# Hybrid encoder trunk, two layers: four conv chunks' weights loaded in the NA stage, three buffers for the rest, C.B products placed per quarter of C, and layer 0's first weights asked for at once

## The chip, the cores and the metric

The kernel runs on the 8 cores of one Trainium2 chip. The batch has 8 sequences, each core computes one of them from end to end, and the cores exchange nothing. The metric is the device time of the slowest core in microseconds (us).

## The reference

For a sequence x of 2048 tokens of width 1024, two layers do the following.

```python
hdn = rmsnorm(x, norm_w[i])                      # 2048 x 1024
u   = hdn @ w_in[i]                              # 1024 x 6688: z | xBC | dt | diff qkvg | NA qkvg
y_ssd  = ssd_branch(z, xBC, dt)                  # width 1024
y_diff = differential_attention(diff qkvg)       # width 512, all 2048 keys
y_na   = neighbourhood_attention(NA qkvg)        # width 512, 8 x 16 window on a 32 x 64 grid
x = x + concat[y_ssd, y_diff, y_na] @ w_out[i]
```

In the SSD branch xBC (1536 columns: x 1024, B 256, C 256) goes through a depthwise convolution of 5 taps and SiLU. Then, in both directions, for chunks of 128 tokens:

```python
scores = einsum('bclhn,bcshn->bhcls', C, B) * decay      # inside a chunk
states = einsum('bclhn,bclhp->bchpn', B * decay, x)      # one state per chunk, carried on
y      = scores @ x + (C @ entering_state) * decay + d_skip * x
```

The products C.B inside a chunk (128 x 128 per chunk and group, 2 groups) are the same for all heads of a group; their diagonal is needed by itself, since the forward and the backward pass both hold it.

## The kernel before, in words

Five instruction streams (TensorE, ScalarE, VectorE, GpSimd, SyncE, called SP in the profile) are written out by hand, with semaphores between them. There is no planner. A `barrier` (line 382) between stages makes every engine wait for all five. The stages are:

1. **First norm** (`hdn_*`). SP loads 16 tiles of x (128 tokens x 1024, 512 KB each) into four buffers; tile tt waits until VectorE has used tile tt - 4. ScalarE squares, GpSimd makes the reciprocal root, VectorE scales, TensorE transposes, ScalarE copies into `hdnT`. GpSimd first sets five constants (`hdn_pool`, line 405), on which ScalarE waits before the first tile, and SP before two stores of zeros. When it has done its last tile, GpSimd asks for the first weights W (`load_qkvg`, line 470: four DMAs of 1024 KB each as bf16, cast from float32 on the way). After its x tiles SP loads the parameters of the differential attention, and VectorE makes the rotary tables of them (`diff_par_dve`, line 616) ahead of the barrier.
2. For each layer: **diff preparation** (q, k, v, gate of all tokens, `prep_*`), **differential attention**, **NA preparation**, **NA** (neighbourhood attention with the z projection between), **conv** (`cv_*`) and **mixing with output projection** (`mo_*`). The W of a following stage is loaded by GpSimd; the DMAs that cast are all on its queue.

The weights W of a preparation stage lie in `Wbuf` (128 x 16384 bf16), in four column blocks with one semaphore each, `w_qkvg`. In the NA stage, `Wbuf` holds z's two blocks in its upper half (`Wz`, loaded by `load_z` when the stage starts). In the conv stage the output projection's weights come into it: rows 8 to 15 of `Wo` by `load_out`, rows 0 to 7 scaled by ScalarE, one half row every sixth slot (`cv_ws`, line 1443).

**The conv stage** computes 12 chunks of 128 columns of xBC: B0, B1, eight of x, C0, C1 (`CONV`). A chunk has four projections of 512 tokens (`cv_proj`, line 1295: 8 matmuls each), which ScalarE copies into `pre`, and four quarters of convolution (`cv_conv`, line 1309), which is five matmuls with diagonal matrices `dg`. The order is one of slots T = 0 to 96, eight a chunk: while s = T mod 8 is below 4, TensorE projects a quarter of chunk n + 1, and from 4 on it convolves a quarter of chunk n. Chunk 0 is projected ahead of slot 0. All four engines walk through the same slots.

Chunk weights are 1024 x 128 columns, 256 KB each as bf16, and are loaded by GpSimd into two buffers `Wc` (`cv_load`, line 1288); the load of chunk n + 2 waits until chunk n is projected. Chunks 0 and 1 are asked for after the barrier, behind two loads of `rind` and four memsets of the halo (`cv_pool`, line 1260). GpSimd also scales the convolved x by the decays (`Xd`, line 1282).

From slot 34 on, each slot has a step of the carried state in both directions, 4 groups of 15 steps in 16 slots each: TensorE adds B.Xd into a PSUM bank (`cv_state_pe`, line 1339, matmul at 1352), ScalarE copies the state out (`cv_cast`, line 1440 of the profile), VectorE multiplies it by the decay (`cv_decay`, line 1499), and the next step's matmul waits for that. SP stores four states at a time (line 1544). The last group has slots 82 to 96.

The C.B products are 8 units r (`cv_G`, line 1357: four 128 x 128 matmuls each, at 1368): group g = r // 4, quarter r % 4. ScalarE copies a unit to bf16 (line 1455), and VectorE takes its diagonal by a multiplication with the identity (1508) and a sum (1511). Units 0 to 3 stand in slots 92 to 95, beside the convolution of chunk 11 (C1); units 4 to 7 stand after the last slot. Unit r waits until unit r - 2 has left its PSUM bank. Then VectorE computes two small coefficients (1531, 1535), and the stage ends.

Of the kernel before, what the change touches and what calls it, by code (L numbers as in the profile page):

```python
# [8 lines left out]
BF16 = mybir.dt.bfloat16  # L9
# [161 lines left out]
def place(c):  # L171
# [19 lines left out]
    c.Wbuf = A.alloc([128, 16384], BF16)  # L191
    c.W8 = c.Wbuf.rearrange("p (k c) -> p k c", c=2048)
    c.Wo = c.Wbuf.rearrange("p (k c) -> p k c", c=1024)
    c.Wz = [c.Wbuf[:, 3 * 4096:4 * 4096].rearrange("p (k c) -> p k c", c=512),
            c.Wbuf[:, 2 * 4096:3 * 4096].rearrange("p (k c) -> p k c", c=512)]
    m = A.mark()
# [91 lines left out]
    S.Btok = [A.alloc([128, NT, 128], BF16) for _ in range(2)]  # L288
    mc = A.mark()
    S.pre = [A.alloc([128, L + 4], BF16) for _ in range(2)]  # L290
    S.Wc = [A.alloc([128, 8, 128], BF16) for _ in range(2)]
    S.dg = [A.alloc([128, 5, 128], BF16) for _ in range(2)]
    S.xst = [A.alloc([128, NT, 128], F32) for _ in range(3)]
    S.Xd = [[A.alloc([128, 4, 256], BF16) for _ in range(4)] for _ in range(2)]
# [30 lines left out]
def signals(c, stack):  # L325
# [8 lines left out]
    c.w_qkvg = [sem("w_qkvg%d" % j) for j in range(4)]  # L334
    c.w_z = [sem("w_z%d" % g) for g in range(2)]
    c.w_o = [sem("w_o%d" % j) for j in range(4)]
    c.w_dt, c.w_c = sem("w_dt"), [sem("w_c%d" % b) for b in range(2)]

    c.h_x = [sem("h_x%d" % i) for i in range(4)]
    c.h_sq, c.h_rs, c.h_hb, c.h_tr, c.h_T = [sem("h_" + n) for n in ("sq", "rs", "hb", "tr", "T")]  # L340
# [148 lines left out]
def prep_pe(c, e, P, u):  # L489
    dec = u % 2 == 1  # L490
    for tt in range(NT + 2):
        T = u * NT + tt
        if tt < NT:
            for j in range(4):
                if tt == 0:
                    e.wait_ge(c.w_qkvg[j], 16 * (u + 1))
                if j == 0 and tt >= 2:
                    e.wait_ge(c.q_t, T - 1)
                if j == 2 and tt >= 1:
                    e.wait_ge(c.q_v, T)  # L500
                if j == 3 and tt >= 1:
                    e.wait_ge(c.q_g, T)
                out = qk_bank(c, tt)[:, j * 512:(j + 1) * 512] if j < 2 else c.bank(2 + j)
                for k in range(8):
                    t = e.matmul(out, c.hdnT[:, k, tt * 128:(tt + 1) * 128], c.W8[:, k, j * 512:(j + 1) * 512],  # L505
                                 start=(k == 0), stop=(k == 7))
                if j >= 1:
                    t.then_inc(c.q_mm, 1)
            if dec:
                dec_pe(c, e, u // 2, tt)  # L510
        if tt >= 2:
            p = tt - 2
# [712 lines left out]

CONV = [("B", 0, 8), ("B", 1, 9)] + [("x", j // 4, j) for j in range(8)] + [("C", 0, 10), ("C", 1, 11)]
NCH = len(CONV)
NUN = NCH + 1  # L1230
# [5 lines left out]
def conv_unit(n):  # L1236
    return n if n < 2 else n + 1
# [22 lines left out]
def cv_pool(c, e, l):  # L1260
    S = c.S
    for b in range(2):
        e.memset(S.pre[b][:, 0:2], 0.0).then_inc(c.c_halo, 1)
        e.memset(S.pre[b][:, L + 2:L + 4], 0.0).then_inc(c.c_halo, 1)
    cv_load(c, e, l, 0)
    cv_load(c, e, l, 1)
    for n in range(NCH):
        if n + 2 < NCH:
            cv_load(c, e, l, n + 2)
        if n == 1:  # L1270
            load_out(c, e, l, [2, 3])
        x = n - 3
        if 0 <= x < 8:

            e.wait_ge(c.c_ev, 4 * (l * NUN + conv_unit(x + 2) + 1))
            for j in range(4):
                for d in range(2):
                    q = j if d == 0 else 3 - j
                    if x >= 2:
                        e.wait_ge(c.b_mm[d], 4 * NST * l + (x // 2 - 1) * NST + min(4 * j + 4, NST))  # L1280
                    hd = 16 * d + 2 * x
                    e.tensor_tensor(out=S.Xd[d][j][:, :, (x % 2) * 128:(x % 2) * 128 + 128].rearrange("p t (h c) -> p t h c", c=64),  # L1282
                                    in0=S.xst[x % 3][:, 4 * q:4 * q + 4, :].rearrange("p t (h c) -> p t h c", c=64),
                                    in1=bc(S.cXd[:, 4 * q:4 * q + 4, hd:hd + 2].unsqueeze(3), [128, 4, 2, 64]),
                                    op=ALU.mult).then_inc(c.b_xd[d], 1)


def cv_load(c, e, l, n):
    if n >= 2:
        e.wait_ge(c.c_use, 4 * (l * NCH + n - 1))  # L1290
    c0 = C_XBC + CONV[n][2] * 128
    e.dma_start(out=c.S.Wc[n % 2], in_=c.w_in[l, :, c0:c0 + 128].rearrange("(k p) c -> p k c", p=128)).then_inc(c.w_c[n % 2], 16)


def cv_proj(c, e, l, n, tb, T):
    S = c.S
    if tb == 0:
        e.wait_ge(c.w_c[n % 2], 16 * (l * NCH // 2 + n // 2 + 1))
    q = 4 * (l * NCH + n) + tb
    if q >= 2:  # L1300
        e.wait_ge(c.c_pre, q - 1)
    for k in range(8):
        if k == 4:
            cv_state_pe(c, e, l, T)
        t = e.matmul(c.bank(tb % 2), S.Wc[n % 2][:, k, :], c.hdnT[:, k, tb * 512:(tb + 1) * 512], start=(k == 0), stop=(k == 7))  # L1305
    t.then_inc(c.c_use, 1)


# [45 lines left out]

def cv_G(c, e, l, r):
    S = c.S
    g = r // 4
    if r % 4 == 0:  # L1360
        e.wait_ge(c.c_ev, 4 * (l * NUN + conv_unit(10 + g) + 1))
    if r >= 2:
        e.wait_ge(c.g_id, 8 * l + r - 1)
    else:
# [7 lines left out]
def cv_pe(c, e, l):  # L1372
# [3 lines left out]
    for T in range(NSLOT):  # L1376
# [4 lines left out]
            cv_conv(c, e, l, n, s - 4, T)  # L1381
        else:
            cv_state_pe(c, e, l, T)
        if n < NCH and s >= 4:
            if n == NCH - 1:
                cv_G(c, e, l, s - 4)
        if T == 15:
            U = l * NUN + 2
            for i in range(4):
# [69 lines left out]
def cv_act(c, e, l):  # L1459
# [3 lines left out]
    for T in range(NSLOT):  # L1463
# [3 lines left out]
        if n < NCH and s < 4:  # L1467
            if n + 1 < NCH:
                cv_pre(c, e, l, n + 1, s)
        elif n < NCH:  # L1470
            cv_out(c, e, l, n, s - 4)
            if n == NCH - 1:
                cv_Gact(c, e, l, s - 4)
        if T == 15:
            U = l * NUN + 2
            for i in range(4):
                e.wait_ge(c.c_out, 4 * U + i + 1)
                e.activation(out=S.Btok[i // 2][:, (i % 2) * 8:(i % 2) * 8 + 8, :],
                             in_=c.bank(OUT[i]).bitcast(BF16).rearrange("p (j c) -> p j c", c=128), func=AF.Copy).then_inc(c.c_ev, 1)
        if T >= 4 and ws_at(T - 4) is not None:  # L1480
            cv_ws(c, e, l, ws_at(T - 4))
    for r in range(4, 8):
        cv_Gact(c, e, l, r)


def cv_dg(c, e, l, n):
# [28 lines left out]
def cv_dve(c, e, l):  # L1515
    S = c.S
    cv_dg(c, e, l, 0)
    for T in range(NSLOT):
# [2 lines left out]
            cv_decay(c, e, l, *step_at(T))  # L1521
        if s == 2 and n + 1 < NCH:
            cv_dg(c, e, l, n + 1)
        if n == NCH - 1 and s >= 4:
            cv_Gdve(c, e, l, s - 4)
    for r in range(4, 8):
        cv_Gdve(c, e, l, r)

    cf = S.coef.rearrange("p t (g h) -> p t g h", g=2)
    e.wait_ge(c.g_red, 8 * (l + 1))  # L1530
# [470 lines left out]

def program_pool(c, e):
    n = 1
    hdn_pool(c, e)
    load_qkvg(c, e, 0, C_DIFF)
    barrier(c, e, n)
    for l in range(NL):
        e.memset(c.D.V[:, :, :, 128:129], 1.0).then_inc(c.q_one, 1)
# [123 lines left out]
```

## Time and profile before

| what | value |
|---|---|
| median of 3 runs shown | 2558.99 us (2555.52 to 2724.82) |
| the profiled execution's own time | 2555.68 us |
| its span on the slowest core, core 0 | 2554.1 us |
| spans of the 8 cores | 2531.9 to 2554.1 us |
| mean granted TensorE clock, core 0 | 0.915 of full speed |
| busy: TensorE / VectorE / ScalarE / GpSimd | 81% / 53% / 59% / 38% of the span |
| DMA queues | q1 (asked for by SP) 195.16 MB; q0 (asked for by GpSimd) 32.64 MB |

A row of the timeline has the start of an instruction (or of a run of equal ones) in us from the span's start, how long it lasted, the engine, the line of the kernel, the operation, out<-in, and in brackets how long the engine sat idle before it and what ended that. PEld is TensorE's load of weights into the array, SPq and POOLq are the queues of SyncE and GpSimd. The DMA share is the mean busy share of 16 DMA engines; it can be over 1 where packets overlap. A wait at line 383 is a wait at the barrier. Times of the profile are the span's; the execution's own time lies 1.6 us above it.

### The profile page before, as it was taken

What the parts mean: (1) busy time and instruction counts of PE and PEld (TensorE: products, weight loads), DVE (VectorE), ACT (ScalarE), POOL (GpSimd) and SP (SyncE); (2) the same over time, 40 slices, a digit from 0 to 9 for tenths busy, and PEclk for the clock granted to TensorE, in tenths of its full rate; (3) what the DMA queues carried; (4) which work ended last, traced back from release to release, by engine and by line L of the source; (5) the groups of instructions that cost most, each with busy time, mean ns of one, the idle gap of its engine ahead of it and who ended that gap; (6) DMA issues with size and microseconds to landing.
All of it is one profiled execution on the core that took longest, in us unless ns stands there. A gap on an engine that the chain in (4) does not pass through costs nothing.

```text
span 2554.1 us, 50449 instructions; the slowest of 8 cores (2531.9 to 2554.1 us)
## 1 busy us (share of the span) xinstructions
PE 2067.5 (81%) x16194; PEld 1127.2 (44%) x16372; DVE 1365.5 (53%) x2042; ACT 1510.7 (59%) x2234; POOL 982.6 (38%) x911
## 2 busy tenths in 40 slices
PE   2686999798778698688838869997978776985998
PEld 1333666454444355334423336664535443552443
DVE  4353455466576214588824534444657770245885
ACT  5234999655565355657623359995545663555663
POOL 3585000155111135278816840002541111543774
PEclk9998999899688899879979989998987998997899
DMA  8202200000522366467651040000023325664784
GB/s 201 39 1 30 46 10 10 13 1 7 141 96 96 74 141 149 140 211 234 198 109 28 1 65 12 12 10 11 1 55 103 117 80 103 135 146 123 245 259 160
DMA packets 198191, 231.03 MB, mean 90 GB/s; under 512 B 42786, under 2 KB 152354, under 8 KB 195892
## 3 DMA queue, kind: packets, MB, share of 16 engines
q1 hardware_dynamic: 147412, 195.16, 24.7%
q0 software_dynamic: 50528, 32.64, 9.7%
q8 instruction: 143, 2.34, 0.4%
q14 instruction: 108, 0.88, 0.1%
HBM read 184.64 MB, written 75.76 MB: 102 GB/s over the span
## 4 chain that ended last, share of the span: by engine, by line
PE 51%; DVE 14%; issue 11%; POOL 9%; ACT 7%; DMA 4%; POOLq 2%; DVEq 1%; another core or an unknown queue 0%; ACTq 0%; SPq 0%
PE psall L683 10%; PE psall L505 8%; PE psall L1305 6%; PE psall L670 6%; POOL arena L602 5%; PE psall L1669 4%; PE psall L841 4%; PE psall L1333 3%; DVE arena L941 3%; POOL arena L592 3%; DMA arena<-w_in 2%; DVE arena L1788 2%; ACT arena L716 2%; PE psall L825 2%; POOLq L383 2%
## 5 line engine op out<-in xcount | busy, mean ns | idle before, releaser
L505 PE MATMUL psall<-arena 128*128 128x512 bf16 x1995 | 456.6, 385 | 112.3 <-DVE arena L554 37.2
L716 ACT ACTIVATE arena<-psall 128x1024 bf16<-128x1024 f32 x512 | 476.3, 1051 | 15.8 <-PE psall L670 15.0
L505 PEld LDWEIGHTS psall<-arena 128*128 128x128 bf16 x2048 | 199.1, 99 | 349.0 <-issue 127.0
L683 PE MATMUL psall<-arena 128*128 128x129 bf16 x4096 | 333.4, 223 | 9.6 <-DVE arena L743 4.9
L683 PEld LDWEIGHTS psall<-arena 128*128 128x128 bf16 x4096 | 236.3, 98 | 136.3 <-issue 131.7
L1669 PE MATMUL psall<-arena 128*128 128x512 bf16 x1008 | 241.4, 383 | 29.4 <-DVE arena L1756 24.2
L914 ACT ACTIVATE arena<-psall 128x640 f32<-128x640 f32 (+1 forms) x256 | 173.3, 679 | 139.2 <-DVE arena L941 88.0
L941 DVE TENSOR_TENSOR arena<-arena 128x640 bf16<-128x640 f32 (+1 forms) x256 | 220.8, 896 | 44.5 <-ACT arena L914 43.7
L602 POOL TENSOR_TENSOR arena<-arena 128x16 f32<-128x16 f32 x64 | 221.0, 3453 | 9.5
L531 ACT ACTIVATE arena<-psall 128x1024 f32<-128x1024 f32 x64 | 65.5, 1024 | 265.3 <-PE psall L505 265.2
L670 PE MATMUL psall<-arena 64*128 64x512 bf16 x1024 | 202.0, 388 | 6.9 <-ACT arena L716 3.9
L964 POOL TENSOR_TENSOR arena<-arena 128x256 bf16<-128x256 f32 x64 | 69.0, 1078 | 343.6 <-DVE arena L954 343.6
L1305 PE MATMUL psall<-arena 128*128 128x512 bf16 x748 | 178.0, 387 | 28.3 <-DMA arena<-w_in 27.2
L841 PE MATMUL psall<-arena 128*128 128x512 bf16 x460 | 154.7, 439 | 50.3 <-DVE arena L856 44.3
L724 POOL TENSOR_SCALAR arena<-arena 128x4 f32<-128x4 f32 x32 | 15.7, 491 | 450.2 <-DVE arena L761 450.2
L1282 POOL TENSOR_TENSOR arena<-arena 128x512 bf16<-128x512 f32 x128 | 132.3, 1061 | 121.8 <-ACT arena L1422 68.0
L1499 DVE TENSOR_TENSOR psall<-psall,arena 128x256 f32<-128x256 f32 x224 | 86.6, 427 | 164.3 <-ACT arena L1440 163.7
L825 PE MATMUL psall<-arena 64*128 64x128 bf16 x1216 | 128.9, 242 | 45.3 <-ACT arena L914 42.7
L554 DVE TENSOR_TENSOR arena<-psall,arena 128x1024 f32<-128x1024 f32 x64 | 78.3, 1224 | 158.6 <-POOL arena L602 158.6
L1669 PEld LDWEIGHTS psall<-arena 128*128 128x128 bf16 x1024 | 97.0, 98 | 138.8 <-issue 40.8
L743 DVE COPY arena<-psall 128x387 f32<-128x387 f32 (+1 forms) x96 | 43.5, 508 | 170.3 <-PE psall L683 170.3
L1305 PEld LDWEIGHTS psall<-arena 128*128 128x128 bf16 x768 | 75.1, 99 | 107.3 <-issue 34.7
(197 smaller groups left out, 3556.1 us busy)
## 6 DMA issues: line engine op xcount, KB each, us to landing
arena<-x SPq DMA_DIRECT2D x48, 512.0 KB, 5.8
arena<-na_tab SPq DMA_DIRECT2D x16, 1344.0 KB, 6.8
arena<-w_in POOLq DMA_DIRECT2D x20, 1024.0 KB, 22.4
sz_d<-arena SPq DMA_DIRECT2D x64, 256.0 KB, 2.0
xs_d<-arena SPq DMA_DIRECT2D x64, 256.0 KB, 3.3
arena<-xs_d SPq DMA_DIRECT2D x32, 512.0 KB, 4.7
arena<-s_d SPq DMA_DIRECT2D x64, 256.0 KB, 5.1
arena<-sz_d SPq DMA_DIRECT2D x32, 512.0 KB, 6.2
```

What stands on the lines that cost most here:

```text
L505: t = e.matmul(out, c.hdnT[:, k, tt * 128:(tt + 1) * 128], c.W8[:, k, j * 512:(j + 1) * 512], start=(k == 0), stop=(k == 7))
L602: e.tensor_tensor(out=ss, in0=ss, in1=bc(c.mhalf, [128, 16]), op=ALU.pow).then_inc(c.q_rs, 1)
L670: t = e.matmul(bank, D.qkT[pr, 4 + h, kt * 128:(kt + 1) * 128], D.qkT[pr, h, qb * 512:(qb + 1) * 512])
L683: t = e.matmul(c.bank(4 + bk)[:, off:off + 129], D.Pt[i % 3][:, a * 128:(a + 1) * 128], D.V[:, kt, h, :], start=(kt == 0 and off == 0), st ...
L716: e.activation(out=D.Pt[i % 3], in_=c.psall[:, (i % 2) * 1024:(i % 2 + 1) * 1024], func=AF.Exp).then_inc(c.a_P, 1)
L825: t = e.matmul(c.psall[:, o:o + 128], N.qkT[pr, 4 + hh // 2, kb * 128:(kb + 1) * 128], N.qkT[pr, hh // 2, i * 128:(i + 1) * 128])
L841: t = e.matmul(c.bank(6), c.hdnT[:, k, tt * 128:(tt + 1) * 128], c.Wz[g][:, k, :], start=(k == 0), stop=(k == 7))
L914: e.activation(out=N.Tb[n % 2][:, 0:nb * 128], in_=c.psall[:, (n % 2) * 1024:(n % 2) * 1024 + nb * 128], func=AF.Exp).then_inc(c.n_T, 1)
L941: e.tensor_tensor(out=N.Pb[n % 3][:, 0:nb * 128], in0=N.Tb[n % 2][:, 0:nb * 128], in1=N.tab[hh % 2][:, base * 128:(base + nb) * 128], op=A ...
L1282: e.tensor_tensor(out=S.Xd[d][j][:, :, (x % 2) * 128:(x % 2) * 128 + 128].rearrange("p t (h c) -> p t h c", c=64), in0=S.xst[x % 3][:, 4 * ...
L1305: t = e.matmul(c.bank(tb % 2), S.Wc[n % 2][:, k, :], c.hdnT[:, k, tb * 512:(tb + 1) * 512], start=(k == 0), stop=(k == 7))
L1669: t = e.matmul(c.bank(4), lhs, c.Wo[:, k, n * 512:(n + 1) * 512], start=(k == 0), stop=(k == 15))
```

## The change

- `Wbuf` gets four more views `Wc4`, rows 4 to 7 of `Wo`. The weights of conv chunks 0 to 3 go there. They are asked for by GpSimd in the NA stage, after z's two blocks, and use the `w_qkvg` semaphores, whose counts are adapted.
- The chunks 4 to 11 use three buffers `Wc` in place of two. The first three are asked for when the conv stage starts, and chunk n + 3 when chunk n is projected. `load_out` of the upper rows then has no wait ahead of it.
- C.B units: `G_at` puts units 0 to 3 into slots 88 to 91 and units 4 to 7 into slots 93 to 96, and each unit waits for its own quarter of C. Nothing stands after the last slot.
- GpSimd asks for layer 0's first W before its memsets.

```diff
+    c.Wc4 = [c.Wo[:, 4 + n, :].rearrange("p (k c) -> p k c", c=128) for n in range(4)]
-    S.Wc = [A.alloc([128, 8, 128], BF16) for _ in range(2)]
+    S.Wc = [A.alloc([128, 8, 128], BF16) for _ in range(3)]
@@ prep_pe
-                    e.wait_ge(c.w_qkvg[j], 16 * (u + 1))
+                    e.wait_ge(c.w_qkvg[j], 16 * (u + u // 2 + 1))
@@ cv_pool
-    cv_load(c, e, l, 0)
-    cv_load(c, e, l, 1)
+    for n in range(4, 7):
+        cv_load(c, e, l, n)
     for n in range(NCH):
-        if n + 2 < NCH:
-            cv_load(c, e, l, n + 2)
+        if 7 <= n + 3 < NCH:
+            cv_load(c, e, l, n + 3)
         if n == 1:
             load_out(c, e, l, [2, 3])
@@ cv_load
-    if n >= 2:
-        e.wait_ge(c.c_use, 4 * (l * NCH + n - 1))
+    if n >= 7:
+        e.wait_ge(c.c_use, 4 * (l * NCH + n - 2))
-    e.dma_start(out=c.S.Wc[n % 2], ...).then_inc(c.w_c[n % 2], 16)
+    e.dma_start(out=cv_w(c, n), ...).then_inc(cv_wsem(c, n), 16)
+def cv_w(c, n):
+    return c.Wc4[n] if n < 4 else c.S.Wc[(n - 4) % 3]
+def cv_wsem(c, n):
+    return c.w_qkvg[n] if n < 4 else c.w_c[(n - 4) % 3]
+def cv_wloads(l, n):
+    return 3 * l + 3 if n < 4 else (3, 3, 2)[(n - 4) % 3] * l + (n - 4) // 3 + 1
@@ cv_proj
-        e.wait_ge(c.w_c[n % 2], 16 * (l * NCH // 2 + n // 2 + 1))
+        e.wait_ge(cv_wsem(c, n), 16 * cv_wloads(l, n))
@@ C.B products
+def G_at(T):
+    r = T - 8 * (NCH - 1)
+    return r if 0 <= r < 4 else r - 1 if 5 <= r < 9 else None
@@ cv_G
-    if r % 4 == 0:
-        e.wait_ge(c.c_ev, 4 * (l * NUN + conv_unit(10 + g) + 1))
+    e.wait_ge(c.c_ev, 4 * (l * NUN + conv_unit(10 + g)) + r % 4 + 1)
@@ cv_pe (cv_act with cv_Gact and cv_dve with cv_Gdve alike)
-        if n < NCH and s >= 4:
-            if n == NCH - 1:
-                cv_G(c, e, l, s - 4)
+        if G_at(T) is not None:
+            cv_G(c, e, l, G_at(T))
...
-    for r in range(4, 8):
-        cv_G(c, e, l, r)
@@ program_pool
+    load_qkvg(c, e, 0, C_DIFF)
     hdn_pool(c, e)
-    load_qkvg(c, e, 0, C_DIFF)
...
         load_z(c, e, l, 0)
         load_z(c, e, l, 1)
+        for j in range(4):
+            cv_load(c, e, l, j)
         na_pool(c, e, l)
```

## Rows read from the trace of the kernel before

**Rows 1.** The page, section 4: the chain of waits by engine.
```profile
PE 51%; DVE 14%; issue 11%; POOL 9%; ACT 7%; DMA 4%; POOLq 2%; DVEq 1%; another core or an unknown queue 0%; ACTq 0%; SPq 0%
```

**Rows 2.** Waits of TensorE over the span: total us, times, longest.
```profile
PE psall L505 <- SPq L383: 37.1, 3, 29.9
```

**Rows 3.** The chain in order of time: start, us, what.
```profile
49.95 30.05 POOLq L383
```

**Rows 4.** Timeline, 38 to 95 us, end of the first stage.
```profile
45.82 1.06 ACT L434 ACTIVATE arena<-arena 128x1024 f32<-128x1024 f32 x1 [1.01 <-DMA arena<-x]
...
47.98 3.72 POOL L473 DMA_DIRECT2D arena<-w_in  x4
...
57.73 0.22 DVE L636 TENSOR_SCALAR arena<-arena 128x128 f32<-128x128 f32 x1
```

**Rows 5.** Windows: stretch, engines' busy us, PEclk, DMA share, GB/s.
```profile
2.00:48.00 46.00, 15.17 (x120) 11.60 (x120) 19.69 (x17) 32.20 (x48) 16.82 (x34) 1.00 0.82 233
48.00:80.00 32.00, 1.01 (x8) 0.78 (x8) 6.87 (x11) 1.82 (x2) 3.70 (x5) 1.00 1.00 142
60.00:70.00 10.00, 0.00 (x0) 0.00 (x0) 0.00 (x0) 0.00 (x0) 0.00 (x0) 1.00 1.16 159
638.00:651.00 13.00, 1.47 (x14) 1.14 (x14) 1.30 (x3) 5.40 (x5) 1.06 (x2) 0.50 0.93 248
```

**Rows 6.** Timeline of the conv stage's start, layers 0 and 1.
```profile
863.80 1.56 DVE L1489 TENSOR_TENSOR arena<-arena 128x640 bf16<-128x640 f32 x2 [6.66 <-SPq L383]
...
872.95 16.00 PE L1305 MATMUL psall<-arena 128*128 128x512 bf16 x63 [14.38 <-DMA arena<-w_in]
...
2124.79 1.56 DVE L1489 TENSOR_TENSOR arena<-arena 128x640 bf16<-128x640 f32 x2 [6.38 <-SPq L383]
...
2134.34 15.90 PE L1305 MATMUL psall<-arena 128*128 128x512 bf16 x59 [12.82 <-DMA arena<-w_in]
```

**Rows 7.** Windows at the conv stage's start, columns as in rows 5.
```profile
860.00:872.90 12.90, 0.00 (x0) 0.00 (x0) 1.56 (x2) 0.60 (x1) 3.06 (x8) 0.50 0.80 125
872.95:876.50 3.55, 3.55 (x9) 1.33 (x10) 0.00 (x0) 0.00 (x0) 0.00 (x0) 0.50 0.26 26
```

**Rows 8.** NA stage of layer 0: timeline, and line 971's DMAs (first tables).
```profile
654.84 1.11 POOL L964 TENSOR_TENSOR arena<-arena 128x256 bf16<-128x256 f32 x1 [15.79 <-DVE arena L954]
...
668.32 0.33 SPq L976 DMA_DIRECT2D arena<-na_tab  x1
...
686.25 2.44 ACT L900 ACTIVATE arena<-arena 128x2688 f32<-128x2688 f32 x1
...
DMA to landing us min/median/max: 8.2/10.7/13.3
```

**Rows 9.** DMA issues from 860 to 930 us: count, size, median us to landing.
```profile
arena<-w_in POOLq DMA_DIRECT2D x7, 256.0 KB, 6.4
```

**Rows 10.** Timeline of the conv stage's end, layer 1, slots 88 to 96 and after.
```profile
2312.43 0.60 PE L1352 MATMUL psall<-arena 128*128 128x256 bf16 x2 [0.25 <-DVE psall L1499]
...
2318.31 0.66 PE L1352 MATMUL psall<-arena 128*128 128x256 bf16 x2
...
2321.14 0.38 PE L1352 MATMUL psall<-arena 128*128 128x256 bf16 x2
...
2328.25 0.60 PE L1352 MATMUL psall<-arena 128*128 128x256 bf16 x2 [1.14 <-DVE psall L1499]
2328.51 0.69 DVE L1508 TENSOR_TENSOR arena<-psall,arena 128x512 f32<-128x512 f32 x1
...
2336.42 0.42 DVE L1531 TENSOR_TENSOR arena<-arena 128x256 f32<-128x256 f32 x1
2336.95 0.42 DVE L1535 TENSOR_TENSOR arena<-arena 128x256 f32<-128x256 f32 x1
```

**Rows 11.** Layer 1, end of the stage: SP's wait; last state stores' landing.
```profile
SPq L384 <- DVEq L383: 5.2, 1, 5.2
...
s_d<-arena SPq DMA_DIRECT2D x2, 192.0 KB, 2.5
```

More of the change, by code:

```diff
@@ L336, in signals @@
     c.w_o = [sem("w_o%d" % j) for j in range(4)]
-    c.w_dt, c.w_c = sem("w_dt"), [sem("w_c%d" % b) for b in range(2)]
+    c.w_dt, c.w_c = sem("w_dt"), [sem("w_c%d" % b) for b in range(3)]
     c.h_x = [sem("h_x%d" % i) for i in range(4)]
@@ L1288, in cv_load @@
 def cv_load(c, e, l, n):
-    if n >= 2:
-        e.wait_ge(c.c_use, 4 * (l * NCH + n - 1))
+    if n >= 7:
+        e.wait_ge(c.c_use, 4 * (l * NCH + n - 2))
     c0 = C_XBC + CONV[n][2] * 128
-    e.dma_start(out=c.S.Wc[n % 2], in_=c.w_in[l, :, c0:c0 + 128].rearrange("(k p) c -> p k c", p=128)).then_inc(c.w_c[n % 2], 16)
+    e.dma_start(out=cv_w(c, n), in_=c.w_in[l, :, c0:c0 + 128].rearrange("(k p) c -> p k c", p=128)).then_inc(cv_wsem(c, n), 16)
+def cv_w(c, n):
[4 more added lines that the diff above has]
+    return 3 * l + 3 if n < 4 else (3, 3, 2)[(n - 4) % 3] * l + (n - 4) // 3 + 1
 def cv_proj(c, e, l, n, tb, T):
@@ L1304, in cv_proj @@
             cv_state_pe(c, e, l, T)
-        t = e.matmul(c.bank(tb % 2), S.Wc[n % 2][:, k, :], c.hdnT[:, k, tb * 512:(tb + 1) * 512], start=(k == 0), stop=(k == 7))
+        t = e.matmul(c.bank(tb % 2), cv_w(c, n)[:, k, :], c.hdnT[:, k, tb * 512:(tb + 1) * 512], start=(k == 0), stop=(k == 7))
     t.then_inc(c.c_use, 1)
@@ L1471, in cv_act @@
             cv_out(c, e, l, n, s - 4)
-            if n == NCH - 1:
-                cv_Gact(c, e, l, s - 4)
         if T == 15:
@@ L1479, in cv_act @@
                              in_=c.bank(OUT[i]).bitcast(BF16).rearrange("p (j c) -> p j c", c=128), func=AF.Copy).then_inc(c.c_ev, 1)
+        if G_at(T) is not None:
+            cv_Gact(c, e, l, G_at(T))
         if T >= 4 and ws_at(T - 4) is not None:
             cv_ws(c, e, l, ws_at(T - 4))
-    for r in range(4, 8):
-        cv_Gact(c, e, l, r)
 def cv_dg(c, e, l, n):
@@ L1523, in cv_dve @@
             cv_dg(c, e, l, n + 1)
[L1524 to L1527, printed above, removed]
+        if G_at(T) is not None:
+            cv_Gdve(c, e, l, G_at(T))
     cf = S.coef.rearrange("p t (g h) -> p t g h", g=2)
```

## The prediction

> **What bounds the kernel now.** I read the page's chain of waits first: TensorE carries half of it, so only a stretch in which TensorE stands still, or another engine closes a stage, is to be had here [rows 1]. The waits of TensorE name the largest single one: 29.9 us at a barrier [rows 2]. In order of time it is the chain's piece on GpSimd's queue at the first barrier, which opens at 80.0 us [rows 3]. The timeline shows why: the last x tile is there at 45.8, GpSimd asks for W only at 47.98, VectorE is done at 57.95, and 22 us pass in which nothing computes [rows 4]. The DMA engines are nearly full before and after: share 0.82 over 46 us, 1.00 over 32 us [rows 5]. The conv stage's two holes are on its timeline: VectorE is through the barrier at 863.80, TensorE starts at 872.95, released by the DMA of w_in; in layer 1 it is 2124.79 and 2134.34 [rows 6]. At the end of the conv stage VectorE closes the stage alone, with the diagonals of the C.B products [rows 10].
>
> **Part 1, W of layer 0 asked for first.** It takes away a late request and puts W's transfer beside x's. Both need the same 16 DMA engines: x, tables and zeros take 46 x 0.82 = 37.7 us of all 16, W 32 x 1.00 = 32.0 us, 69.7 together [rows 5]. From 2 us on at share 1.0 that ends at 71.7; at the 1.16 that the middle of W's own transfer shows [rows 5], at 62. (If W moved only in the gaps that x leaves, 46 x 0.18 = 8.3 us of it would be done by 48, and the end would again be 71.7.) The other thing that can close the barrier is x: VectorE ends 12.2 us after the last x tile has landed (45.8 to 57.95: that tile, then the rotary tables) [rows 4]. How an SP transfer fares beside one of GpSimd is seen where the NA stage loads two tables of 1344 KB on SP and two blocks of z's weights on GpSimd: in 13 us at 248 GB/s 3.22 MB moved, 2.75 of it the tables [rows 5, 8]. SP's queue ran at 2.75/13 = 212 GB/s, where x alone at full share has 233/0.82 = 284: three quarters. So x needs 37.7 x 284/212 = 51 us in place of 46; with the first tile some 2 us later the last one lands at about 53 to 55 and VectorE ends at 65 to 67. W is then the later of the two, at 62 to 72. I take the barrier at 70, nearer to share 1.0, which the whole of W's own transfer had: **10 us less**. Ends: 18 less (barrier at 62), or 2 more (rival 1). GpSimd's memsets come behind four requests, 3.7 us later [rows 4]; ScalarE needs them when x lands at about 9, and the zero stores behind them are read in the mixing stage only. Each of these is covered by x's own landing; without that cover it would cost the 3.7 us.
>
> **Part 2, four chunks' weights loaded in the NA stage.** TensorE's conv start moves from its DMA to the barrier: 872.95 - 863.95 = 9.0 us and 2134.34 - 2124.95 = 9.4 us, taking TensorE to start 0.15 us behind VectorE [rows 6]: **18.4 us less**. The clock is no further gain: it is already at the low level (0.50) from 860 on, and the first 3.55 us of matmuls run at 0.50 [rows 7]; starting 9 us earlier the same low stretch is paid, between nothing and 2 us (half of it) saved. What is late next: the halo memsets and diagonal tiles are ready at 865.5, before the first conv of chunk 0, which follows four projections. Chunks 4 to 6, asked for at the stage's start with two rind loads ahead and w_out's 2 MB behind, land in some 6.4 us each [rows 9] and are first used 24 slots later. Three buffers then ask one chunk further ahead than two, and GpSimd's wait for a chunk's use stands at the same slot as now, so the scaling work behind it moves nowhere. In the NA stage GpSimd issues four more requests, about 0.9 us each, 3.7 in all; its first product is at 654.84 after 15.79 us idle, which covers them [rows 8]. Their data comes behind z's in GpSimd's queue, when the first tables are in. Next to meet them is the third table, asked for at 668.32, landed after about 7, read by ScalarE at 686.25: 11 us of cover [rows 8]. Cost nothing; if the cover were gone, the four chunks are 1 MB, 7.4 us at 142 GB/s, a layer.
>
> **Part 3, C.B products per quarter.** Nothing is added, eight products a layer move. VectorE pays 1.58 us for each (five from 2328.51 to 2336.42 [rows 10]). The chain of state steps sets the slots 88 to 91, one per 1.47 us (2312.43 to 2318.31); slot 92 took 2.83, the three after it, with conv and product, 2.37 each (2321.14 to 2328.25). From slot 96 to the end of the diagonals there are 8.1 us. After the change products 0 to 3 follow the state steps of 88 to 91: three intervals go from 1.47 to 2.37 and slot 92 stays at 2.83, as its conv hides product 3; slot 93's interval falls from 2.37 to about 1.9 (slot 92 has no product). Slot 96 is then 3 x 0.90 - 0.47 = 2.2 us later, and behind it stand two products instead of five: 3 x 1.58 = 4.7 us less. Net 2.5 a layer, **5 us less**. Bounds: nothing, if the product slots take 3.2; 3.5 a layer if the intervals stretch half as much. SP's last state stores are no obstacle: they are in 3.9 us behind slot 96 (9.1 to the stage's end less the 5.2 that SP waits for VectorE; 2.5 of it is the DMA [rows 11]), where VectorE will end 4.3 behind it.
>
> **Sum.** 10 + 18.4 + 5 = 33.4 off the profiled execution's 2555.7: 2522. The median of the three shown, 2559.0, is 3.3 above it; I forecast **2523**.
>
> **Rivals.**
> 1. x and W take equal turns. Then W's 32.0 us of work end near 2 + 64 = 66 and x's 37.7 near 68 to 72, VectorE 12.2 behind: the barrier at 80 to 82, part 1 worth 0 to -2. Time 2532 to 2534. For it: both phases are near full share. Against: the split of bytes in the NA stage [rows 5]. The Trainium skill ("DMA: Bandwidth & Descriptors", section "Queues, rings and completion order") says that each engine goes round between the queues that have work, a packet of descriptors at a time; by that, this rival holds; the NA rows disagree with equal halves.
> 2. Part 3's slots stretch: TensorE at the low clock (0.50 at the conv start [rows 7]) with conv and product in one slot; part 3 gives nothing, time 2527.
> 3. Slower than before: packets asked for by GpSimd go ahead of SP's. In the first stage x then waits for W, 32 us, and the barrier comes at 58 + 32 = 90, 10 later. In the NA stage the first table waits for z (16 us) and the chunks (7 to 20): it lands at 661 to 674 and not at 645, 16 to 29 later, twice. 2555.7 + 10 - 23.4 + 32 to 58 = 2574 to 2600. It decides against the change from 7 us of table delay a layer. Against it: the first table landed 8.2 us after its issue, with z asked for beside it [rows 8].
> 4. x is hardly disturbed: barrier at 62, part 3 worth 7, part 2 worth 20: 2511. For it: x's phase has gaps (0.82), and W alone reached 1.16 [rows 5]. Against: beside the tables the share was 0.93.
>
> **Chances.** Forecast 0.58, rival 1 0.20, rival 2 0.11, rival 4 0.08, rival 3 0.03. The range takes in all but rival 3 and the far ends: 2509 to 2540, the upper end being rival 1 with part 3 at nothing and 2.5 of the scatter between runs. A measurement of this kernel can tell about 2% (51 us) from no change; only savings beyond rival 4 reach that: faster 0.03, within 0.94, slower 0.03.
>
> **What would show it.** Step 1: the first barrier opening at 66 to 72, last x landing at 53 to 59, and whether VectorE or W closes it. Step 2: TensorE's first projection within 0.3 us of the barrier, no wait for w_in in the conv stage, the first table still landed in about 8 us. Step 3: slots 88 to 92 at 2.4 us, and two diagonals behind slot 96. A first barrier at 80 or a first table 7 us late would break the forecast.

## The result, and the profile after

The changed kernel takes 2534.1 us (median of five executions, 2524.2 to 2708.1) where the kernel before, measured beside it, takes 2558.2 (2555.4 to 2724.8). The ratio is 0.9898, with a 95% interval of 0.9877 to 0.9919: 1.0% less, inside the 2% that was called "no change". Ratios here and below leave disturbed executions out; a median given beside them does not, and can lie high for that reason. The forecast was 2523, the range 2509 to 2540.

In the profile after, the slowest core is core 3 with a span of 2532.5 us, the fastest core 1 with 2508.9. Since cores differ by 24 us, one core's span is a poor measure of a gain of 24. The table below is worked out from the traces of all cores: the time between one barrier and the next, as the mean of the eight cores (us).

| stage | before | after | after less before | forecast |
|---|---|---|---|---|
| first norm, to the first barrier | 79.5 | 77.5 | -1.9 | -10 |
| NA, layer 0 / 1 | 222.6 / 218.6 | 221.8 / 222.1 | -0.8 / +3.5 | 0 |
| conv, layer 0 / 1 | 211.8 / 211.1 | 198.8 / 199.2 | -13.0 / -12.0 | -11.5 / -11.9 |
| all others, each | | | -0.4 to +0.6 | 0 |
| sum of all stages | | | -24.1 | -33.4 |

So the two conv stages gave what was forecast and a little more, and the first stage gave a fifth of its forecast. The rows of the changed kernel say the same.

**The first barrier.** The changed kernel, timeline of its first 100 us (columns as in the rows of before):

```profile
1.57 3.72 POOL L474 DMA_DIRECT2D arena<-w_in  x4 [0.89 <-POOLq L2083]
...
51.46 9.60 SPq L612 DMA_DIRECT2D arena<-diff_lambda  x1
...
57.30 1.06 ACT L435 ACTIVATE arena<-arena 128x1024 f32<-128x1024 f32 x1 [0.89 <-DMA arena<-x]
...
71.39 0.20 DVE L621 TENSOR_SCALAR arena<-arena 128x64 f32<-128x64 f32 x1 [10.44 <-DMA arena<-diff_subln]
...
77.19 0.22 DVE L637 TENSOR_SCALAR arena<-arena 128x128 f32<-128x128 f32 x1
...
77.71 22.58 PE L506 MATMUL psall<-arena 128*128 128x512 bf16 x91 [15.49 <-SPq L384]
```

And the barrier's line 384 in the same kernel, 70 to 80 us (line and queue, operation, count: duration in ns, start): the drain is what each engine waits in until its own work is done.

```profile
L384 POOLq DRAIN  x1: 13214/13214/13214, 58.9 to 58.9; - x1
L384 DVEq DRAIN  x1: 406/406/406, 77.1 to 77.1; - x1
```

The question is who comes last. GpSimd's drain ends at 58.9 + 13.2 = 72.1: that is W, whose last request, made at 4.4, lands 67.5 us later. VectorE's ends at 77.5, and it closes the barrier. The last x tile is there at 57.3, against 45.8 before [rows 4]; but VectorE's table work starts only at 71.4, behind a wait of 10.4 us for the last of four small parameter loads. Its own work is as long as before: 6.0 us from 71.39 to 77.4, where it was 6.0 to 57.95 [rows 4]. The DMA issues of the same kernel from 0 to 62 us (KB each, median us to landing):

```profile
arena<-x SPq DMA_DIRECT2D x16, 512.0 KB, 8.6
...
arena<-diff_lambda SPq DMA_DIRECT2D x1, 128.0 KB, 16.7
...
arena<-diff_subln SPq DMA_DIRECT2D x1, 64.0 KB, 10.2
arena<-cs_tab SPq DMA_DIRECT2D x1, 0.5 KB, 16.2
```

The same view of the kernel before, from 40 to 52 us, with x's end and, from 48 on, the first packets of W beside them:

```profile
arena<-diff_lambda SPq DMA_DIRECT2D x1, 128.0 KB, 7.8
...
arena<-diff_subln SPq DMA_DIRECT2D x1, 64.0 KB, 5.3
arena<-cs_tab SPq DMA_DIRECT2D x1, 0.5 KB, 7.9
```

Each small load takes about twice as long beside W. (cs_tab is counted here with 0.5 KB; the table is 2048 x 128 numbers, 1 MB.) And these lines of the kernel before, from its timeline, show how soon they were used:

```profile
42.07 4.42 SPq L611 DMA_DIRECT2D arena<-diff_lambda  x1
...
51.94 0.19 DVE L620 TENSOR_SCALAR arena<-arena 128x64 f32<-128x64 f32 x1 [2.46 <-DMA arena<-diff_subln]
```

That is 6.1 us behind the last x tile's 45.82, where the changed kernel has 14.1. The bracket says how much of it is a wait for the load: 2.5 us before and 10.4 after. The other 3.7 us, in both kernels, pass until VectorE has used the last x tile.

**The conv stage's start.** The changed kernel, timeline, both layers:

```profile
858.76 1.56 DVE L1503 TENSOR_TENSOR arena<-arena 128x640 bf16<-128x640 f32 x2 [6.85 <-SPq L384]
...
858.91 15.29 PE L1320 MATMUL psall<-arena 128*128 128x512 bf16 x64 [5.57 <-SPq L384]
...
2116.95 1.56 DVE L1503 TENSOR_TENSOR arena<-arena 128x640 bf16<-128x640 f32 x2 [7.02 <-SPq L384]
...
2117.21 15.89 PE L1320 MATMUL psall<-arena 128*128 128x512 bf16 x64 [5.64 <-SPq L384]
```

TensorE starts 0.15 and 0.26 us behind VectorE, released by the barrier, where 9.15 and 9.55 us lay between them and a DMA of w_in ended the wait [rows 6]. The 64 matmuls of the first two chunks take 15.29 us, where they took 16.00 (63 are on record) [rows 6]: 0.7 us less, since the granted clock of the first 3.55 us is 0.62 of full speed and not 0.50, the low level, [rows 7], as this window of the changed kernel shows (columns as in rows 5):

```profile
858.91:862.46 3.55, 3.55 (x11) 1.35 (x12) 1.41 (x2) 0.25 (x1) 3.23 (x9) 0.62 0.40 63
```

In layer 1 the first 3.55 us run at 0.50 in both kernels, although TensorE had stood still for 5.6 us only, as in layer 0. The low stretch ends sooner all the same: over the first 5.69 us the granted clock is 0.66, where it was 0.50 before. By these two figures layer 1 gets 5.69 x 0.16 = 0.9 us back (an estimate; rows 6 do not show it, as they hold only 59 of the 64 matmuls in 15.90 us).

**The NA stage's start.** The changed kernel, timeline of layer 0:

```profile
634.52 0.83 SPq L972 DMA_DIRECT2D arena<-na_tab  x2
...
636.79 3.52 POOL L1294 DMA_DIRECT2D arena<-w_in  x4
...
642.77 1.28 ACT L901 ACT_TABLE_LOAD   x1 [8.36 <-DMA arena<-na_tab]
...
652.64 1.10 POOL L965 TENSOR_TENSOR arena<-arena 128x256 bf16<-128x256 f32 x1 [12.33 <-DVE arena L955]
...
666.11 0.33 SPq L977 DMA_DIRECT2D arena<-na_tab  x1
...
686.07 2.44 ACT L901 ACTIVATE arena<-arena 128x2688 f32<-128x2688 f32 x1
```

The four requests of the conv chunks take 3.52 us of GpSimd's time, which still sits idle for 12.3 us afterwards (15.8 before [rows 8]). The first table is used 8.25 us after its request (landing 8.2 before [rows 8]), the third 20 us after its request.

**The conv stage's end.** The changed kernel, timeline of layer 1: slots 88 to 92 and slot 96 by their state step, then the last diagonal and SP's first request of the next stage.

```profile
2293.99 0.60 PE L1367 MATMUL psall<-arena 128*128 128x256 bf16 x2 [0.25 <-DVE psall L1513]
...
2295.48 0.60 PE L1367 MATMUL psall<-arena 128*128 128x256 bf16 x2 [0.54 <-DVE psall L1513]
...
2297.70 0.60 PE L1367 MATMUL psall<-arena 128*128 128x256 bf16 x2 [1.27 <-DVE psall L1513]
...
2299.75 0.70 PE L1367 MATMUL psall<-arena 128*128 128x256 bf16 x2 [1.10 <-DVE psall L1513]
...
2301.80 0.70 PE L1367 MATMUL psall<-arena 128*128 128x256 bf16 x2
...
2311.43 0.60 PE L1367 MATMUL psall<-arena 128*128 128x256 bf16 x2 [0.58 <-DVE psall L1513]
...
2314.45 0.69 DVE L1525 TENSOR_REDUCE arena<-arena 128x4 f32<-128x512 f32 x1
...
2316.31 1.39 SPq L1619 DMA_DIRECT2D arena<-csp_d  x4
```

Slots 88 to 96 take 17.44 us (2293.99 to 2311.43) instead of 15.82, 1.6 more. From slot 96 to the next stage's first request there are 4.9 us instead of 9.1 [rows 10, 11].

### The profile page after: what moved, and what is told of

It reads as the page before. It is cut to its first block, busy times and chain, and to the rows that moved or that the text cites. A ratio compares the mean times of both kernels' runs of the same rounds, so it can differ in the third digit from the quotient of the medians.

```text
span 2532.5 us, 50629 instructions; the slowest of 8 cores (2508.9 to 2532.5 us)
## 1 busy us (share of the span) xinstructions
PE 2090.5 (83%) x16372; PEld 1127.1 (45%) x16372; DVE 1364.6 (54%) x2042; ACT 1510.6 (60%) x2234; POOL 977.6 (39%) x911
## 4 chain that ended last, share of the span: by engine, by line
PE 53%; DVE 13%; issue 11%; POOL 9%; ACT 7%; DMA 5%; SPq 1%; POOLq 1%; DVEq 1%; ACTq 0%
PE psall L684 10%; PE psall L506 8%; PE psall L1320 6%; PE psall L671 6%; POOL arena L603 5%; PE psall L1681 5%; PE psall L842 4%; PE psall L1348 3%; POOL arena L593 3%; DVE arena L942 3%; DVE arena L1800 2%; ACT arena L717 2%; PE psall L826 2%; DVE arena L555 2%; DMA arena<-w_in 2%
## 5 line engine op out<-in xcount | busy, mean ns | idle before, releaser
L506 PE MATMUL psall<-arena 128*128 128x512 bf16 x2048 | 464.2, 386 | 94.1 <-DMA arena<-w_in 36.8
L506 PEld LDWEIGHTS psall<-arena 128*128 128x128 bf16 x2048 | 199.5, 99 | 336.8 <-issue 116.1
L684 PEld LDWEIGHTS psall<-arena 128*128 128x128 bf16 x4096 | 236.3, 98 | 136.4 <-issue 131.8
L1681 PE MATMUL psall<-arena 128*128 128x512 bf16 x1024 | 245.0, 384 | 25.3 <-DVE arena L1768 22.5
L842 PE MATMUL psall<-arena 128*128 128x512 bf16 x512 | 166.9, 438 | 42.6 <-DVE arena L857 42.6
L1320 PE MATMUL psall<-arena 128*128 128x512 bf16 x768 | 180.0, 384 | 11.2 <-SPq L384 11.2
L1681 PEld LDWEIGHTS psall<-arena 128*128 128x128 bf16 x1024 | 97.2, 98 | 139.6 <-issue 42.1
L1456 ACT ACTIVATE arena<-psall 128x256 bf16<-128x256 f32 x240 | 80.9, 381 | 63.7 <-PE psall L1367 63.7
```

The source lines that it names most:

```text
L684: t = e.matmul(c.bank(4 + bk)[:, off:off + 129], D.Pt[i % 3][:, a * 128:(a + 1) * 128], D.V[:, kt, h, :], start=(kt == 0 and off == 0), st ...
L842: t = e.matmul(c.bank(6), c.hdnT[:, k, tt * 128:(tt + 1) * 128], c.Wz[g][:, k, :], start=(k == 0), stop=(k == 7))
L1320: t = e.matmul(c.bank(tb % 2), cv_w(c, n)[:, k, :], c.hdnT[:, k, tb * 512:(tb + 1) * 512], start=(k == 0), stop=(k == 7))
L1681: t = e.matmul(c.bank(4), lhs, c.Wo[:, k, n * 512:(n + 1) * 512], start=(k == 0), stop=(k == 15))
```

## The experiments

Where a stage's time is given it is the mean over the eight cores between barriers, as above. Two executions of the changed kernel gave 77.5 and 75.9 us for the first stage, so differences of 1.6 us in it are not to be trusted alone.

**1. Part 1 alone.** The kernel before with this edit:

```diff
 program_pool
+    load_qkvg(c, e, 0, C_DIFF)
     hdn_pool(c, e)
-    load_qkvg(c, e, 0, C_DIFF)
```

> Part 1 alone, on the kernel before. Theory: behind the last x tile stand the four parameter loads, which now share with W, so VectorE closes the first barrier at 77.3 (mean over the cores 77.5, before 79.5); all other stages as before; time 2 us below the kernel before. Rival: part 1 is worth its forecast 10 us and the other parts take it back: barrier at 70, time 10 below.

Ratio 0.9998 (0.9987 to 1.0009). First stage 76.6 us, 2.9 less than before; conv 212.2 and 210.3, as before. The barrier's line in this kernel, 50 to 95 us:

```profile
L383 POOLq DRAIN  x1: 13916/13916/13916, 57.3 to 57.3; - x1
...
L383 DVEq DRAIN  x1: 409/409/409, 75.3 to 75.3; - x1
```

W is in at 71.2, VectorE comes at 75.7. It is the picture of the whole change: the loss lies in part 1 itself.

**2. Part 2 alone.** The changed kernel with W asked for late and the C.B products where they were.

> Part 2 alone (four chunks' weights in the NA stage, three buffers). Theory: each conv stage is 9.2 to 10 us shorter (mean 211.5 to 202), the NA stages have their old length (mean of the two layers 220.6, within 1.5), time 18 to 20 us below. Rival: the four loads cost the NA stage 1.3 us or more a layer (222 or more), so time only 15 to 17 below.

Ratio 0.9932 (0.991 to 0.9954), 17.4 us of 2558. Conv 201.7 and 202.5: 10.1 and 8.6 less. First stage 78.9. Part 2 is two thirds to three quarters of the whole gain. By the forecast it was 18.4 of 33.4, a little over half; its own size came out, the share grew as part 1 fell short.

**3. Part 3 alone.** The kernel before with `G_at`, the products at its slots, and each product's wait for its own quarter.

```diff
+def G_at(T):
+    r = T - 8 * (NCH - 1)
+    return r if 0 <= r < 4 else r - 1 if 5 <= r < 9 else None
@@ cv_pe, cv_act, cv_dve
-        if n == NCH - 1 and s >= 4: ... s - 4
-    for r in range(4, 8): ...
+        if G_at(T) is not None: ... G_at(T)
```

> Part 3 alone. Theory: conv stages 2.7 us shorter each (slots 88 to 96 stretch by 1.6, behind slot 96 stand 4.8 in place of 9.1), time 5 to 6 below. Rival: the stage loses more than that after weights come early (state chain in another phase), so alone it gives 1.5 or less a layer.

Ratio 0.9996 (0.998 to 1.0012). Conv 208.7 and 209.6: 3.1 and 1.5 less. Set against part 2 alone, the changed kernel's conv is 2.9 and 3.3 less. The four differences have a mean of 2.7 a layer. The whole time cannot show it: 5 us are 0.2% of it, less than the interval is wide.

The parts add up: 2.9 in the first stage by part 1, 18.7 in conv by part 2, 4.6 by part 3, 26.2 together, and the changed kernel has 1.9 + 25.0 = 26.9.

**4. The small loads early, beside W and x.** The changed kernel with the four parameter loads of layer 0 asked for behind the fourth x tile, their use where it was:

```diff
 hdn_sp, at tt == 4
             e.dma_start(out=c.s_d[1][NT - 1], in_=H.z0).then_inc(c.w_sn, 16)
+            diff_par_sp(c, e, 0)
 program_sp
     hdn_sp(c, e)
-    diff_par_sp(c, e, 0)
```

> The changed kernel with the four parameter loads of layer 0 asked for behind the fourth x tile, not behind the sixteenth. Theory (it is their place that costs): last x tile 2 us later (59), VectorE ends about 10 us behind it, W lands at 67 to 68, the barrier opens at 68 to 69, 9 us less than the changed kernel (time 2525). Rival (it is their volume that costs; the engines are full): x is held up by as much as the tail gets shorter, the barrier stays at 76 to 77.

Ratio 0.9931 (0.9912 to 0.9951), and the first stage 80.7 us, 3.2 more than the changed kernel's; neither theory nor rival had it that late. Timeline of this kernel, 7 to 85 us:

```profile
9.30 15.35 SPq L613 DMA_DIRECT2D arena<-diff_lambda  x1
...
28.31 40.68 SPq L403 DMA_DIRECT2D arena<-x  x12
...
46.83 1.06 ACT L436 ACTIVATE arena<-arena 128x1024 f32<-128x1024 f32 x1 [27.64 <-DMA arena<-x]
```

SP stands in the issue of diff_lambda for 15.35 us (9.60 in the changed kernel), and the fifth x tile, asked for at 28.3, keeps ScalarE waiting for 27.6. So an early place alone was no cure: beside four tiles of x and W the small loads cost more than at the end.

**5 to 7. W held back.** Number 4, with the tables made between tiles 7 and 8, and W asked for ahead of GpSimd's work on its third tile (x5_t2) or sixth (x5_t5 and, timed, x5_t5_timed):

```diff
 hdn_pool, loop over tt
+        if tt == 5:            # 2 in x5_t2
+            load_qkvg(c, e, 0, C_DIFF)
 hdn_dve, loop over tt
+        if tt == 8:
+            diff_par_dve(c, e, 0)
```

> The changed kernel with the parameter loads behind the fourth x tile, W asked for by GpSimd ahead of its third tile (about 15 us), and VectorE's rotary tables made between tiles 7 and 8. Theory (small packets of one queue wait a turn each for a large W packet of the other): the parameters land by about 20 us as they have no W beside them for most of the time, x loses 5 us to them, VectorE's work ends within 6 us of the last x tile (60 to 63), and the barrier opens when W is in, at 68 to 72: 6 to 9 us below the changed kernel's 77.5. Rival (the four loads are slow wherever they stand beside x): x stalls for 15 us or more again and the barrier is at 77 or later.

> As the one before, but W asked for ahead of GpSimd's sixth tile (about 25 to 30 us), surely behind the parameters' landing. Theory: parameters landed by 18, nothing stalls, W gets less time beside x and closes the barrier at 71 to 76. If it is at or below the one before, part of the parameters still met W there.

> The changed kernel with the four parameter loads of layer 0 asked for right behind the fourth x tile, W asked for ahead of GpSimd's work on the sixth tile, and the rotary tables made between tiles 7 and 8. Theory 1 (the small loads beside W made the tail): first stage 72 us as in its one look, 5.5 us less than the changed kernel, everything else alike, so 2528 to 2530 us when the changed kernel gives 2534. Theory 2 (the stage's end is given back at the next barrier, since W is needed at once): first stage 72, but the following stage longer by as much, time 2534. A third possibility: the one look was an early one, first stage 75 and 2531 to 2532.

x5_t2: ratio 0.9883 (0.9854 to 0.9913), first stage 72.9. W is asked for at 14.5 there and the last small load is in only at 32.1, so they still overlap, and x still stalls 16.6 us once. x5_t5: 2524.3 us in a single execution, first stage 71.8; timed, ratio 0.9884 (0.9864 to 0.9904, from two executions), first stage 72.7. In these two the small loads are in before W is asked for at 29.8. They were expected to be in by 18, with no stall of x; they are in at about 26, with one. Timeline of x5_t5_timed, first 75 us:

```profile
7.17 10.70 SPq L617 DMA_DIRECT2D arena<-diff_lambda  x1
...
27.75 1.06 ACT L438 ACTIVATE arena<-arena 128x1024 f32<-128x1024 f32 x1 [9.70 <-DMA arena<-x]
```

So even without W, behind x tiles that are still on their way, SP stands 10.7 us in the issue and x stalls once for 9.7. The barrier's line in x5_t5_timed:

```profile
L384 POOLq DRAIN  x1: 9659/9659/9659, 64.2 to 64.2; - x1
L384 DVEq DRAIN  x1: 1316/1316/1316, 65.0 to 65.0; - x1
```

Now VectorE is done at 66.3, and W closes the stage at 73.9; in x5_t5 and x5_t5_timed it does so on all eight cores. In x5_t2 ScalarE closes it on seven of the eight, with its copies of the last tile, 1 to 3 us behind GpSimd, since x came late. With the tail gone, 3 to 6 us of part 1's missing 8 are there.

**8 and 9. Do x and W take turns by packet?** x in rows of 2 KB instead of 4 KB, two DMAs a tile, in the changed kernel (a_half) and, as a control, in the kernel before (b_half):

```diff
-        e.dma_start(out=H.xt[tt % 4], in_=c.x_in[tt * 128:(tt + 1) * 128, :]).then_inc(c.h_x[tt % 4], 16)
+        for h in range(2):
+            e.dma_start(out=H.xt[tt % 4][:, h * 512:(h + 1) * 512],
+                        in_=c.x_in[tt * 128:(tt + 1) * 128, h * 512:(h + 1) * 512]).then_inc(c.h_x[tt % 4], 16)
...   # waits on h_x count 32 a tile; z_st, which shares a count with it, is adapted
```

> The changed kernel with each x tile loaded as two halves, rows of 2 KB in place of 4 KB, bytes the same. Theory (the two queues take turns by packet): x gets fewer bytes per turn beside W, its landing goes from a median of 8.6 us to 11 or more, the last tile from 57 to 63 or later, the barrier from 77.5 to 83 or later, with W in earlier than before (66). Rival (turns by bytes or by engine time): last tile within 2 us of 57, barrier within 2 us of 77.5.

> Control: the same halves in the kernel before, where W comes after x. Both theories: x phase at most 3 us longer, barrier at 80 to 82. A much longer phase would mean that rows of 2 KB are slow by themselves.

DMA queues of the changed kernel from 15 to 50 us (packets, MB, time of the packets as a share of 16 engines). q1 is SP's queue, here x and, up to about 21 us, two stores of zeros of 256 KB; q0 is W:

```profile
q1 hardware_dynamic: 1805, 6.06, 54.9%
q0 software_dynamic: 2342, 2.37, 51.3%
```

Up to 30 us, while SP's queue is never empty for long, the counts are equal. The same view of the changed kernel from 15 to 30 us:

```profile
q1 hardware_dynamic: 891, 2.73, 59.3%
q0 software_dynamic: 890, 0.90, 46.3%
```

After that, W has the more packets (1805 to 2342 over the whole stretch). The view from 15 to 50 us of a_half:

```profile
q0 software_dynamic: 2865, 2.88, 60.0%
q1 hardware_dynamic: 2660, 4.84, 48.6%
```

With half the bytes in an x packet, SP's queue moves 4.84 MB in place of 6.06 and W 2.88 in place of 2.37; the packet counts come out 2660 to 2865, while the shares of time are 48.6% to 60.0%. So it is packets that take turns, not equal times. The last x tile is there at 68.1 (57.3 in the changed kernel), W already at 61.9 (its last request, made at 4.4, lands 57.5 us later). In b_half the last x tile is at 48.4 against 45.8, and the first stage 79.7 against 79.5: the small rows by themselves are not the reason. The end is another matter. The timeline of a_half:

```profile
68.14 1.06 ACT L437 ACTIVATE arena<-arena 128x1024 f32<-128x1024 f32 x1 [0.74 <-DMA arena<-x]
72.51 0.20 DVE L623 TENSOR_SCALAR arena<-arena 128x64 f32<-128x64 f32 x1 [0.71 <-DMA arena<-diff_subln]
```

W is through, so the small loads land at once and VectorE waits 0.7 us, not 10.4: first stage 78.4 us, 0.9 more than the changed kernel, although x came 11 us later. The theory's late x came (68, "63 or later"), its barrier of 83 or later did not.

**10 and 11. The small loads on GpSimd's queue, ahead of W** (x6_pool), and the changed kernel again beside it (after_again). Only the queue that asks is changed, nothing is held back:

```diff
 program_pool
+    diff_par_sp(c, e, 0)          # on GpSimd, with a semaphore of its own
     load_qkvg(c, e, 0, C_DIFF)
 program_sp
-    diff_par_sp(c, e, 0)
 hdn_dve, loop over tt
+        if tt == 8:
+            diff_par_dve(c, e, 0)
```

> The changed kernel itself, once more, beside the two below on the same chip, so that they can be set against it. Expected from its first timing: 2534 to 2536 us, 0.990 of before; first stage 77.5 us in the mean over the cores.

> The changed kernel with the four parameter loads of layer 0 asked for by GpSimd, ahead of W's four requests, instead of by SyncE behind x; rotary tables made between tiles 7 and 8; nothing held back. Theory 1a (the loss came from SyncE standing in the issue of the small loads, with x behind it, or with nothing but x's tail behind it): nothing stands on SyncE now, x comes without a long stall (under 8 us), last x at 57 to 60 us, VectorE ends some 10 us behind it, W is in at 67 to 71 since 1 MB of tables goes ahead of it: first stage 70 to 73 us, time 2527 to 2530. Theory 1b (the loss comes from the turns that small packets get beside W and x, whatever queue asks): the loads are in GpSimd's queue ahead of W and W waits for them there, x at its own pace meets them alone; the loads take over 15 us, W is in at 76 or later, first stage 77 to 82 us, 2534 to 2538. Theory 3 (x itself loses to GpSimd's queue): last x at 62 or later, first stage 75 to 78.

after_again: 0.9888 (0.9866 to 0.9911), first stage 75.9. x6_pool: 0.9871 (0.9856 to 0.9886), first stage 72.0, in the band of theory 1a. Timeline of x6_pool on its slowest core, core 3, its first requests, and below it the barrier's lines on the same core:

```profile
3.51 0.58 POOL L615 DMA_DIRECT2D arena<-diff_lambda  x1
...
4.60 3.57 POOL L477 DMA_DIRECT2D arena<-w_in  x4
```

```profile
L385 POOLq DRAIN  x1: 3797/3797/3797, 72.4 to 72.4; - x1
...
L385 ACTq DRAIN  x1: 1046/1046/1046, 75.8 to 75.8; - x1
```

GpSimd asks for diff_lambda in 0.58 us, where SP stood in it for 9.60; the load still takes 18.9 us to land, behind the 1 MB table in the same queue. But theory 1a missed one thing: x came late after all (last tile at 63.7 on core 0, where theory 1a had 57 to 60 and theory 3 had 62 or later; on core 3 ScalarE reaches it at 70.1). On core 0 W closes the stage at 71.0. On core 3 W is in at 76.2, and ScalarE, late with the last tile, closes it at 76.9; it is so on three of the eight cores.

Of all kernels x6_pool has the lowest ratio. Its first stage is 3.9 us shorter than that of the changed kernel beside it, but the intervals 0.9856 to 0.9886 and 0.9866 to 0.9911 overlap, so the whole time does not tell them apart. All three variants with the tail gone, x5_t2, x5_t5_timed and x6_pool, have a first stage of 72 to 73.

## Why the prediction was right, and where it was wrong

**What bounds the kernel** was read rightly: barrier, two DMA waits and the diagonals were the places, and no other stage moved by more than 0.6 us except NA.

**Part 1** was forecast at 10 and measured 1.9 (2.9 alone). Its own sign, a first barrier at 66 to 72, was missed with 77.5. Its terms, one by one:
- The last x tile: forecast 53 to 55, measured 57.3. The three quarters taken from the NA stage [rows 5, 8] were near, but in part by luck: by the same stretch of before, SP's queue moved its 2.75 MB there in 288 packets, more than twice the size of x's, and bytes go by packet size.
- W in: forecast 62 to 72, taken as 70; measured 72.1. That is close to the sum of all DMA work at share 1.0, 71.7. The 1.16 of W's own middle was not had: the share was 1.03 where both ran, as this window of the changed kernel shows:

```profile
2.00:48.00 46.00, 11.12 (x88) 8.51 (x88) 14.63 (x14) 24.18 (x35) 14.20 (x33) 1.00 1.03 238
```

- **The step that failed is "VectorE ends 12.2 us after the last x tile".** It was read as "that tile, then the rotary tables". In truth the 12.2 us were 3.7 for the tile, 2.5 of waiting for the last small load, and 6.0 for the tables. The wait was put at nothing although it is the end of a transfer, and it stood just where W was moved to. It became 10.4 us, the other two stayed at 3.7 and 6.0, and the tail was 20.1 and not 12.2. With a tail of 12.2 VectorE would have been done at 69.5, ahead of W. The sign stood in the timeline of before: what released the table work was a DMA, after a wait of 2.5 us.
- So of 8.1 us missed, 2.1 are W (72.1 for 70) and 5.4 the tail (77.5 for 72.1); the rest is that before's mean over the cores is 79.5 and not core 0's 80.0.

Runs 5 to 7 and x6_pool take the tail away; the stage is then closed by W, or by ScalarE with the last x tile, and has a mean over the cores of 71.8 to 72.9 (single cores 68 to 77). This is shown. What W's end itself would need to come earlier was not tried.

**Why the wait grew** has two parts. One is shown: the two queues are served by turns of packets while both have work. DMA queues of the changed kernel from 61 to 65 us, all x tiles being in:

```profile
q1 hardware_dynamic: 322, 0.65, 54.6%
q0 software_dynamic: 318, 0.33, 52.7%
```

As many packets of the one as of the other, 2.0 KB and 1.0 KB each; from 57.3 to 72 us SP's queue has 895 packets, nearly all of them of the small loads, and W's 945. An x packet has 4 KB (a row of 1024 numbers) and one of W 1 KB. The small loads' packets have 0.5 to 2 KB, so each of their bytes costs more turns. In the kernel before, the same loads had almost no W beside them, and were in 6.1 us behind the last tile; in a_half, with W through, VectorE waited 0.7 us. The Trainium skill ("DMA: Bandwidth & Descriptors", section "Queues, rings and completion order") says that an engine goes round between its queues a packet at a time. The trace agrees in so far as the profile's packets come 322 to 318; whether these are the page's packets is not shown. The other part is SP's own standing in the issue of diff_lambda, 4.42 us before, 9.60 in the changed kernel, 15.35 in number 4, 10.70 in x5_t5_timed with x but not W beside it, 3.50 in a_half once W was in. That it grows with what is still on its way is what these numbers suggest. It delays what SP asks for behind it; how much of the 10.4 us wait it makes is not shown.

**Rival 1** had its mechanism half right and its reading wrong. The queues do take turns, but of packets, not of time: with x at 4 KB SP's queue gets 6.06 MB of 8.43, so W ended at 72.1 and x at 57.3, where the rival had 66 and 68 to 72. With x cut to 2 KB (a_half) its picture appears, W at 61.9 and x at 68.1. Its number for the end (2532 to 2534) was met by another way: the small loads behind x, not x itself.

**Part 2** was forecast at 18.4 and 0 to 2 for the clock. Alone it measured 18.7; the start moved by 9.0 and 9.3 us, the clock gave 0.7 in layer 0 and about 0.9 in layer 1. Nothing came late in its place. The four loads in the NA stage were forecast at nothing. In layer 0 that holds: over thirteen executions the stage has 221.4 us with part 2 (nine) and 221.6 without (four), at a granted clock of 0.828 and 0.827. In layer 1 it is 220.6 with and 218.5 without, at 0.835 and 0.842. The changed kernel's 222.1 came at 0.829. The stage is longer where the clock is lower, on the cores of one execution too; whether all of the 2.1 us is clock stays open, but the same four loads cost nothing that can be seen in layer 0.

**Part 3** was forecast at 2.5 a layer and measured 2.7 on average. Its halves: slots 88 to 96 1.6 us longer for 2.2 forecast, the end 4.2 shorter for 4.7. The slots themselves were not evenly 2.4: from 88 to 92 they read 1.49, 2.22, 2.05 and 2.05, and the four up to 96 take 9.63.

**The sum**: 33.4 forecast; 26.9 in the three stages; 24.1 in the whole, with NA's 2.7 against it. The median of 2534 is 11 above the forecast and within its range, which rival 1 had widened; that it fell there is no credit to part 1's mechanism. The forecast's last step does not add up either: 33.4 off the median of 2559.0 is 2525.6, and 2523 takes in 0.7 of the 3.3 us between the two bases. The times of the rivals stand on the profiled execution alone, without the 3.3.

## What to carry to other kernels

When a large transfer is moved beside others, divide the stretch up to the barrier into transfers and work, and price every transfer in it anew, the small ones at the end above all. Price two queues by counting packets: while both have work, each gets as many as the other, so bytes go by packet size. Small parameter loads belong ahead of the large stream in its own queue, or the stream is held until they are in; merely early, on the other queue beside both streams, they cost more (80.7 us). The sum of all DMA work at share 1.0 is then a fair estimate of the stage's end (here 70 us of work from 2 us on, stage 72 in the mean, 68 to 77 by core).

## What was not expected of the hardware

- A queue's share of the DMA engines followed the packet size: halving x's packets took SP's queue from 6.06 to 4.84 MB in 35 us and W from 2.37 to 2.88.
- Four small loads of 1.3 MB together are in 6.1 us behind the last x tile with almost nothing beside them, and 14.1 us beside a stream of 1 KB packets.
- SP stood 3.5 to 15.4 us in asking for one load of 128 KB (diff_lambda), the longer the more was on its way beside it; GpSimd asked for the same in 0.58 us.
- After a wait of 5.6 us at the conv stage's start instead of 14.4 us, TensorE's first 3.55 us ran at a granted clock of 0.62 and not 0.50 in layer 0. In layer 1, after 5.6 us instead of 12.8, they ran at 0.50 in both kernels, and the clock rose sooner (0.66 against 0.50 over the first 5.69 us).
